# First attention: both score pairs of a step inserted at once, four score banks, one projection bank

**Profiler page.** One profiled execution on the slowest core, in us unless ns is written; L12 is line 12 of the kernel. 1 busy time (PEld: TensorE's weight loads), 2 busy tenths in 40 slices (PEclk: granted clock), 3 DMA queues, 4 the chain that ended last, 5 costly groups with the idle time before them and its releaser, 6 DMA issues.

```text
span 1987.7 us, 26775 instructions
## 1 busy us (share of the span) xinstructions
PE 1940.0 (98%) x9868; PEld 1606.7 (81%) x9868; DVE 1490.0 (75%) x2598; ACT 906.2 (46%) x1735; POOL 322.9 (16%) x278
## 2 busy tenths in 40 slices
PE   8999999999999999999999999999999999999998
PEld 6777787888888788887788888888878777888786
DVE  7778877688888988878889998684376266777744
ACT  6456644655556543333532243562253245555532
POOL 0043433333432000000200001200020012222200
PEclk9999999999999999999999999999999999999999
DMA  4185951465665555444131156334122310101212
GB/s 166 63 241 169 264 133 43 173 196 177 201 193 175 170 169 155 139 170 147 60 133 43 32 149 157 102 121 149 43 110 75 101 35 27 41 27 44 110 55 95
DMA packets 79825, 241.30 MB, mean 121 GB/s; under 512 B 9296, under 2 KB 24144, under 8 KB 75728
## 3 DMA queue, kind: packets, MB, share of 16 engines
q1 hardware_dynamic: 73120, 192.12, 29.5%
q0 software_dynamic: 4272, 38.75, 8.1%
q10 hardware_dynamic: 2304, 8.73, 1.1%
HBM read 195.57 MB, written 68.16 MB: 133 GB/s over the span
## 4 chain that ended last, share of the span: by engine, by line
PE 86%; DVE 7%; ACT 3%; issue 2%; DMA 1%; POOL 1%; SPq 0%; DVEq 0%; ACTq 0%; POOLq 0%
PE banks L177 26%; PE banks L178 26%; PE banks L179 26%; PE banks L1039 3%; PE banks L1022 3%; PE banks L1055 1%; ACT logits L1232 1%; PE banks L1057 1%; DVE wL L172 1%; DMA raw<-in_wstream 1%; DVE mod_junk L2228 1%; DVE logits L1108 1%; PE banks L356 0%; DVE hm L2248 0%; DVE logits L1144 0%
## 5 line engine op out<-in xcount | busy, mean ns | idle before, releaser
L177 PE MATMUL banks<-u2H,wH 128*128 128x512 f32 (+1 forms) x704 | 259.9, 369 | 6.4 <-POOL u2L L439 3.1
L178 PE MATMUL banks<-u2L,wH 128*128 128x512 f32 (+1 forms) x704 | 255.7, 363 | 0.0
L179 PE MATMUL banks<-u2H,wL 128*128 128x512 f32 (+1 forms) x704 | 255.6, 363 | 0.0
L172 DVE TENSOR_TENSOR wL<-raw,wH 128x1024 fp32r<-128x1024 f32 x101 | 125.6, 1244 | 84.9 <-ACT wH L167 84.7
L1263 POOL TENSOR_SCALAR logits<-logits,stat 128x256 f32<-128x256 f32 (+3 forms) x96 | 120.7, 1297 | 309.3 <-DVE stat L1138 309.2
L2641 DVE SCALAR_TENSOR_TENSOR conv_out<-conv_in,par,conv_out 128x1295 f32<-128x1295 f32 x108 | 162.7, 1568 | 0.6
L177 PEld LDWEIGHTS banks<-u2H,wH 128*128 128x128 f32 x704 | 132.9, 189 | 29.9 <-issue 6.5
L179 PEld LDWEIGHTS banks<-u2H,wL 128*128 128x128 f32 x704 | 132.8, 189 | 21.2
L178 PEld LDWEIGHTS banks<-u2L,wH 128*128 128x128 f32 x704 | 133.0, 189 | 19.7 <-issue 0.2
L167 ACT CAST wH<-raw 128x1024 fp32r<-128x1024 f32 x101 | 105.8, 1047 | 80.7 <-DMA raw<-in_wstream 78.6
L177 PE MATMUL banks<-kpH,formH 128*128 128x512 f32 x336 | 131.9, 393 | 4.4 <-DVE hm L2248 2.4
(11 more groups left out here) (449 smaller groups left out, 5157.4 us busy)
## 6 DMA issues: line engine op xcount, KB each, us to landing
raw<-in_wstream SPq DMA_DIRECT2D x101, 512.0 KB, 3.6
mod_w<-in_mod_w SPq DMA_DIRECT2D x48, 512.0 KB, 4.1
hidden_scratch<-hid SPq DMA_DIRECT2D x64, 256.0 KB, 3.4
sraw<-in_sstream SPq DMA_DIRECT2D x28, 512.0 KB, 5.9
sums_scratch<-in_sblocks POOLq DMA_DIRECT2D x12, 1024.0 KB, 12.0
kpR<-hidden_scratch SPq DMA_DIRECT2D x24, 512.0 KB, 5.6
formR<-sums_scratch SPq DMA_DIRECT2D x28, 256.0 KB, 2.7
side_sum<-side_tap POOLq DMA_DIRECT2D x11, 647.5 KB, 5.3
```

Of the source, the lines that this page charges most:

```text
L172: eng.tensor_tensor(wL[:, u % R, :], raw[:, u % R, :], wH[:, u % R, :].bitcast(F32), ALU.subtract)\
L177: first = pe.matmul(out, aH, bH, start=start, stop=False, skip_group_check=more)
L178: pe.matmul(out, aH, bL, start=False, stop=False, skip_group_check=more)
L179: return first, pe.matmul(out, aL, bH, start=False, stop=stop, skip_group_check=more)
```

**Timings so far.**

| | before |
|---|---|
| median time of 3 runs | 1994.61 us |
| the profiled execution: its time | 1989.52 us |
| the profiled execution: its span | 1987.7 us |
| PE busy | 1940.0 us (98%) |
| DVE busy | 1490.0 us (75%) |
| ACT busy | 906.2 us (46%) |
| share of PE in the chain that ended last | 86% |
| granted TensorE clock, mean | 0.998 |

**Computes.**

```python
def swa_mixer(h, w_qkv, sinks, w_o):          # T=1024, BLOCK=128, 16 heads of 64, 2 KV heads
    q, k, v = jnp.split(h @ w_qkv, ...)
    kb, vb = with_prev(k), with_prev(v)       # each block of 128 and the one before
    s = jnp.einsum('bnqkgd,bnskd->bnkgqs', q, kb) * (HD ** -0.5)
    logits = jnp.where(mask, s + bias, NEG)
    m = jnp.maximum(jnp.max(logits, axis=-1, keepdims=True), sink)
    p = jnp.exp(logits - m)
    probs = p / (jnp.sum(p, axis=-1, keepdims=True) + jnp.exp(sink - m))
    o = jnp.einsum('bnkgqs,bnskd->bnqkgd', probs, vb)
    return o.reshape(B_, T, SWA_HEADS * HD) @ w_o
```

**Change tried.** The scores of both pairs of a step are issued in slot `x` = 0 (`scores_at=(0, 0)`), while VectorE still reads pair 0 in slot 0 and pair 1 in slot 1. The banks are dealt anew: 4 for scores, 2 for transposes, 1 for the output, 1 for projection jobs (before: 2, 2, 1, 3); the last 11 output jobs use three banks again. The pace is 2 pieces a slot from the start, so that jobs end in the middle of a slot, and with `fill_first` VectorE and ScalarE empty a job, or split weights, ahead of other parts of their slot. The second attention keeps its order.

```diff
--- before.py
+++ after.py
@@ -85,7 +85,7 @@
 
     def __init__(self, k, x):
         self.k, self.x = k, x
-        self.pair, self.turns, self.exps, self.sums, self.fill = None, [], range(0), False, 0
+        self.pair, self.scores, self.turns, self.exps, self.sums, self.fill = None, [], [], range(0), False, 0
 
 
 class Filler:
@@ -879,7 +879,8 @@
 
         def mixed_attention(name, steps, X, pairs, t_tiles, chunks, heads, W, QH, QL, KH, KL, vzH, vzL, in1, sink_of, logits,
                             pT, vsrc, vblocks, bulk, pace, gate=None, chain_max=False, zeroed=None, waits=(), out_lows=None,
-                            q_ready=None, factor=lambda st: 1.0, rings=(2, 2, 4, (2, 3, 4)), vz_free=None):
+                            q_ready=None, factor=lambda st: 1.0, rings=(2, 2, 4, (2, 3, 4)), vz_free=None, o_banks=2, scores_at=None,
+                            fill_first=False):
 
 
 
@@ -916,6 +917,8 @@
                     at = [p * (X - 1) // max(NP - 1, 1) for p in range(NP)]
                     if k < N and x in at:
                         slot.pair = at.index(x)
+                    if k < N:
+                        slot.scores = [p for p in range(NP) if (scores_at or at)[p] == x]
                     if k >= 2:
                         slot.turns = [(k - 2, y) for y in (2 * x, 2 * x + 1) if y < len(t_tiles(steps[k - 2]))]
                     if 1 <= k <= N:
@@ -949,7 +952,7 @@
 
             def o_half(k, kv):
 
-                return banks[:, O_BANK + k % 2, 256 * kv:256 * kv + 256]
+                return banks[:, O_BANK + k % o_banks, 256 * kv:256 * kv + 256]
 
             def v_high(kv, b, n):
 
@@ -1043,8 +1046,8 @@
                 def weigh(k, x):
                     g = tidx[k] + x
                     vb, off, hss, mults = t_tiles(steps[k])[x]
-                    if x == 0 and gate and k >= 2:
-                        pe.wait_ge(added, k - 1)
+                    if x == 0 and gate and k >= o_banks:
+                        pe.wait_ge(added, k - o_banks + 1)
                     if x == 0 and not gate and k >= 1:
                         pe.wait_ge(o_lo, k)
                     pe.wait_ge(p_lo, before["p_lo"] + g + 1)
@@ -1069,8 +1072,8 @@
                     fill.upto(half(i))
                     for tile in weighed(i):
                         weigh(*tile)
-                    if slot.pair is not None:
-                        scores(slot.k, slot.pair)
+                    for p in slot.scores:
+                        scores(slot.k, p)
                     for tile in slot.turns:
                         turn(*tile)
                     fill.upto(slot.fill)
@@ -1163,9 +1166,11 @@
 
                 for i, slot in enumerate(plan):
                     done = finished(i)
+                    if fill_first:
+                        urgent.upto(half(i))
                     if slot.sums:
                         denominators(slot.k - 1)
-                    if i:
+                    if i and not fill_first:
                         urgent.upto(plan[i - 1].fill)
                     if slot.pair is not None:
                         logit(slot.k, slot.pair)
@@ -1175,6 +1180,8 @@
                         gate_out(done)
                     elif done is not None:
                         out_low(dve, done)
+                    if fill_first:
+                        fill.upto(half(i))
                     for tile in slot.turns:
                         low(*tile)
                     if i == X:
@@ -1283,11 +1292,11 @@
         WO_U = W0["wo"]
         WO_TAIL = WO_TILES.index((7, 1, 0))
 
-        FILL_BANKS = 3
+        FILL_BANKS, WO_RING = 1, 21
 
         def fill_bank(j):
 
-            return bank(5 + j % FILL_BANKS)
+            return bank(7 if j < 8 + WO_RING else 5 + (j - 8 - WO_RING) % 3)
 
         def wo_piece(j):
 
@@ -1339,7 +1348,7 @@
                         pe.wait_ge(swa_o_lo, 8 * half + 4 * ti + 4)
                         if j < FILL_BANKS:
                             pe.wait_ge(qkv_drained, 12 + 8 + j - FILL_BANKS + 1)
-                        pe.wait_ge(wo_drained, j + 1)
+                        pe.wait_ge(wo_drained, FILL_BANKS + (j if j < WO_RING else j - 2))
                     w = slice((4 * f + k) * P, (4 * f + k) * P + P)
                     a = 4 * half + k
                     g, m = mm3(pe, fill_bank(8 + j), wH[:, u % R, w], wL[:, u % R, w], aH[:, a, TN * ti:TN * ti + TN],
@@ -1444,17 +1453,17 @@
 
         def pace1(i):
 
-            if i < 15:
-                return Q_PIECES * (i + 1) // 15
-            if i < 21:
-                return Q_PIECES + 8 * (i - 14) // 6
-            return min(Q_PIECES + 40, Q_PIECES + 8 + (i - 20) * 2)
+            if i < 17:
+                return 2 * i + 1
+            return min((33, 35, 37, 39, 39)[i - 17] if i < 22 else 2 * i - 3, Q_PIECES + 40)
 
         def chunks_ready(pe, st):
             if st == (0, 0):
                 pe.wait_ge(qkv_drained, 12)
                 pe.wait_ge(raw_lo, 7)
             if st == (0, 1):
+                pe.wait_ge(qkv_drained, 12 + 7)
+            if st == (4, 1):
                 pe.wait_ge(qkv_drained, 12 + 8)
 
         swa_sp, swa_pe, swa_dve, swa_act, swa_pool = mixed_attention(
@@ -1463,7 +1472,7 @@
                         lambda head, off, w, st: bias8[:, head // 8 * 4 + head % 4, off:off + w], lambda head: head,
                         logits1, pT1, vT, NB, (heads_pe, heads_act, heads_dve, heads_sp, residual_dve), pace1, zeroed=vz1_zero,
                         waits=[(bias_loaded, 32), (ctx_step, 6)], out_lows=swa_o_lo, q_ready=chunks_ready,
-                        factor=lambda st: CG_FACTOR if st[1] else 1.0, rings=(2, 2, 4, (2, 3)))
+                        factor=lambda st: CG_FACTOR if st[1] else 1.0, rings=(4, 4, 6, (4, 5)), scores_at=(0, 0), fill_first=True)
 
 
         A_U = A_R
```

**Outcome.** Slower: a run takes 0.99% more time than it did.

| | before | changed |
|---|---|---|
| median time of 4 runs | 1994.73 us | 2013.56 us (2012.09 to 2015.47) |
| ratio to before, 95% interval | 1 | 1.0099 (1.0081 to 1.0116) |
| the profiled execution: its time | 1989.52 us | 2013.14 us |
| the profiled execution: its span | 1987.7 us | 2011.3 us |
| start of the first output-projection matmul | 173.6 us | 192.8 us |

The kernel became 0.99% slower, 18.8 us by the medians. The two spans differ by 23.6 us, more than the medians do, because the profiled execution of before was 5.2 us faster than the median of its runs. Of the 23.6 us, 22.5 are there when the attention's last projection matmul starts; behind it nothing was given back (1.1 us more were lost).

A forecast was written before the change was run, and what follows sets the result against it. TensorE was taken as the limit where the change acts, with VectorE close behind. Costs of 10 + 8 less gains of 6 and 3 made 9 us slower, about 2003 us, range 1984 to 2018 us.

The forecast's parts named there:

- VectorE is close behind TensorE: From 184 to 234 us TensorE busy 49.12, VectorE 42.68 of 50 us; tighter coupling can cost more than TensorE's small gain.
- Stalls at the query hand-overs: Query part: the one bank's emptying stands behind exponentials and logits; stalls of 3, 2, then 1 us each, some 10 us.
- The output part: Odd slots: VectorE's work takes 6.1 us against 5.1 until low parts are wanted, plus a weight split; about 8 us lost.
- 16 insertions saved: Attention steps: 16 insert their scores once instead of twice, at 0.4 us an insertion; saves about 6 us.
- 3 us of bank waits: TensorE's few waits for score banks may give back 3 us more.
- The way to the other side: Four score banks let VectorE and ScalarE run ahead, bank empty in time: 1985 us; faster by over 0.2% given 0.30.

**Why the prediction was right in direction and wrong in size.**

**The outcome and its main cause.** The kernel went from 1994.7 to 2013.6 us. The main cause is the new pace and order of the work beside the attention: with these two put into the kernel before, and three projection banks, two score banks and two insertions a step as ever, it took 2013.4 us (ratio 1.0100, 1.0083 to 1.0116), and its attention ended 18.4 us later than before, of 22.5 us in the changed kernel. The new pace alone cost 8.2 us and the new order alone, in the first 20 slots, 8.5 us. The single bank and the single insertion, which name the change, nearly cancel. Starting from the new pace and order with two banks and two insertions (2012.4 us), going to one projection bank (and four score banks instead of three) cost 17.8 us (2030.2 us), and the single insertion then gave 16.6 us back (2013.6 us).

**How it costs.** In the query part, VectorE and ScalarE take turns within each step: logits, low parts, normalising and the next logits, then eight exponentials, then casts. Before, VectorE made the low parts that TensorE waits for ahead of emptying a job and splitting weights. Now these two, 0.69 and 1.2 us, stand in front, and the emptying waits for ScalarE's half of it, which stands behind the exponentials: with pace and order alone VectorE lost 5.8 us in three such waits, before 0.6 us in one. By the starts of the exponentials, eight steps from the second on took 11.7 us each before (103.29 to 197.03 us), 12.6 with pace and order changed, and 13.2 in the changed kernel. TensorE's waits for low parts rose from 3.4 to 16.0 us in the run with pace and order alone. Of the 16.0 us, 10.2 are in the query part. With one bank TensorE meets the delay there at the bank instead, 13.5 us of it, and the 6.3 us of waits for low parts all come in the output part. The fewer pieces a slot of the new pace also give TensorE less to do beside each step; that this is how the pace costs is argued from the steps' lengths, 11.7 to 12.1 us with the pace alone, and part of it is low clock.

**The forecast, term by term.**

- *VectorE is close behind TensorE, and tighter coupling can cost more than the insertions save.* Right, and it gave the direction.
- *Stalls at the query hand-overs, where one bank has to be emptied before the next job begins, 10 us.* Mechanism right, size a little low: they were 13.5 us, and 11.3 net, since 2.2 us of waits for low parts went away in this part. The first two were put at 3 and 2 us and were 3.67 and 0.76; the later ones at 1 us and were 1.0 to 2.1. What was missing is what stands before the emptying: VectorE empties behind the output's low part, that waits for ScalarE's cast of the high part, and in the step from 134 to 151 us of the changed kernel that cast stood behind a weight cast of 0.94 us. The forecast named the output's low part, but on ScalarE counted the exponentials only.
- *The output part, 8 us, from low parts and splits.* Near: the waits there rose from 1.2 us to 8.7 us (6.3 for low parts, 2.0 for the residual that frees the bank, 0.4 for scores). The part's own length, first to last output matmul, rose by only 3.3 us, 152.5 to 155.8 us, because the saved insertions lie in it, and one slot of attention less, since the query part now ends a slot later. (The forecast took a logit at 0.40 us; the trace of before has 47.5 us for 112, 0.42 each, which changes little.)
- *16 insertions saved, 6 us, and 3 us of bank waits.* This step failed: the 9 us were about 3.5. The bank waits gave 0.6 us, since they were 1.0 us in all. The insertions can only be estimated, as what is left: all longer waits and lower clock come to 25.3 us (13.5 at the query hand-overs, 2.0 for the residual, 2.9 more for low parts, 0.7 more at the first wait of the attention, 6.8 of clock, less 0.6 for scores), but the attention ended only 22.5 us later, so some 3 us remain for them, 0.2 us each instead of 0.4. The same sum for the run with pace and order alone, where no insertion is saved, gives 17.7 of 18.4 us, so it is good to about 1 us. The timeline of the changed kernel agrees in the main: the switches into and out of an insertion cost 0.09 + 0.10 + 0.08 = 0.27 us. The forecast also counted the slow start of the second projection matmul behind it, but transposes nearly always stand between, and they leave that cost where it was (0.32 us at 263.05 us of the changed kernel).
- *The way to the other side: with four score banks the helpers run ahead and the bank is empty in time.* It did not happen: at each of the eight query hand-overs TensorE waited, 0.76 to 3.67 us.
- *No term for the clock.* This is the other step that failed: the clock was put at nothing. TensorE's granted clock from 84 to 184 us was 1.00 before and 0.93 after, worth up to 6.8 us by 4 us windows. The trace of the kernel before probably overstates the difference, as it is an execution with a mean clock of 0.998 over the whole kernel. Its 14 launches beside the experiments had 0.994 to 0.997, 0.995 in the mean, and the four of the changed kernel 0.993. Among those 14, four with 0.994 took 1994.9 to 1996.3 us and two with 0.997 took 1991.4 and 1992.8 us, about 1 us for each thousandth and 2 at most (a thousandth of the time). By that I estimate 2 to 4 us of the 18.8 us for the clock. The timeline of the changed kernel shows the lower clock: after the longest wait a projection matmul starts 0.43 us after the one before it, where 0.23 is usual.

```profile
100.37 0.80 PE L177 MATMUL banks<-uH,wH 128*128 128x512 f32 x1 [3.67 <-DVE aL L1385]
...
101.39 0.63 PE L179 MATMUL banks<-uH,wL 128*128 128x512 f32 x1
...
101.82 0.63 PE L177 MATMUL banks<-uH,wH 128*128 128x512 f32 x1
```

The windows view of the same kernel, with the clock third from the end, behind the waits of 3.67 and 2.07 us:

```profile
100.00:104.00 4.00, 3.63 (x9) 2.91 (x10) 3.93 (x16) 0.53 (x1) 1.94 (x4) 0.57 0.00 0
...
124.00:128.00 4.00, 4.00 (x13) 3.09 (x12) 3.90 (x17) 0.00 (x0) 0.00 (x0) 0.57 1.04 215
```

TensorE ran at 1.2 GHz, the lower of its two levels, for most of these stretches. The Trainium skill (TensorE: Matmul & The Clock Gate, section "Wait — 56ns, not 53.3ns?") gives 426.7 ns from start to start for 512 columns at the lower level and 215.7 ns at the upper; by that page the 0.43 us agree, and the usual 0.23 us of this trace are a little more than its figure.

**What that means for the sum.** The forecast was 10 + 8 - 6 - 3 = +9 us, and 18.8 us were measured. Its costs, 18 us, were right in sum: the same waits grew by 18.4 us (11.3 in the query part, 7.1 in the output part), with some luck, since the single stalls were not as forecast. Its gains, 9 us, were about 3.5, and the clock, 2 to 4 us between usual launches, and 0.7 us at the first wait of the attention were missing: 18.4 + 0.7 - 3.5 + 2 to 4 is 17.6 to 19.6 us. The forecast also put the query stalls down to the single bank, and that holds only in part: with three banks and the same pace and order most of this time was lost at the low parts instead. It did price the order (the weight split ahead of the low parts) for the output part alone; the query part is where it cost most.

**What stays open.** The clock was low at the start of the attention in the traces of all changed variants, even where TensorE began as before and waited 2.7 us, and it was 1.00 in the only trace of the kernel before, an execution 5.2 us faster than the median. Whether that low clock belongs to the changes or to that one execution isn't settled; it is 1.7 us in the changed kernel's trace and up to 3.4 in others. The reordering meant to free the bank early was spoilt by a weight load, so an order that frees the bank and makes the low parts early was not tried. Nor was the other way round: four score banks, one projection bank and the single insertion with the old pace and order. So how much pace and order cost in company with one bank isn't measured, and "nearly cancel" holds for the new pace and order alone. The single insertion with more projection banks can't be had here, since 4 + 2 + 1 + 1 banks are all eight.

**What to carry to other kernels.**

When a change makes an engine wait at a new place, give it back the old resource before blaming the new one: with three banks instead of one most of the same time was lost at another wait, because two helper engines in turn set the length of a step. On an engine that is 85% busy, what it does first in a slot matters as much as how long it takes; put what the bottleneck waits for ahead of emptying and weight splits. And when several parts of a change are bound together, measure them as a ladder, since a loss of 17.8 us and a gain of 16.6 us can hide in a sum near zero. Compare the end of the changed stage in the traces as well as the medians: here they gave 18.4 of 22.5 us and 18.7 of 18.8 us for the same part.

**What the runs showed of the hardware.**

Some waits of TensorE were paid for twice. In the changed kernel, of the eight hand-over waits, those of 3.67 and 2.07 us were followed by stretches at the lower clock (0.57 granted over the next 4 us), as 1.72 us lost each, while those of 0.76 to 1.53 us from 111 to 165 us had none behind them. The last long one, 1.83 us at 178 us, lay in a stretch of 0.85 and 0.73. The length of the wait does not decide it. With pace and order alone, waits of 2.78 us (up to 113.79 us) and 2.33 us (up to 191.64 us) had a clock of 1.00 behind them. In the kernel before, a wait of 2.69 us at 84 us had no low clock behind it, and the same wait in the run with the new order alone had 0.63 from 84 to 88 us. The Trainium skill (TensorE: Matmul & The Clock Gate, section "What's actually happening") says that the same kernel shows different numbers of slow matmuls at its start from run to run. No kernel was profiled twice here, so no trace shows that directly; but the mean granted clock of the same kernel before differed from launch to launch, 0.994 to 0.997.
